# Pacing the first loads, moving one weight load forward, and loading the residual rows into their own tiles, in a hybrid decoder step

## The diff under test

It does five things.

- At the start, the loads of x tiles 5, 6 and 7 alternate with the first three H slabs, where the three tiles stood first. The products follow by turns: one H slab on the first block, then 128 columns of C on the second block (two pieces of 256 columns before). All casts of H are on VectorE (two were on ScalarE).
- `w_pool_up` is loaded ahead of the u products of the second block, whose running sums are GpSimd's, and not behind them.
- In the third block the scalings of tiles 13 to 16 come behind the b products (positions 3, 7, 11, 15) and not at positions 2, 6, 10, 14.
- For the output projection, x is loaded straight into `x_res` by SyncE's queue, tiles 0 to 9 during the gate stage (m = 3 to 7, gated on the stage's progress) and tiles 10 to 16 at its end; the residual addition then works in place. The four rotating buffers go.
- `x_res[:, SG[t], :]` takes the place of `x_res[:, t, :]` everywhere, an order of slots in which those that come free early are used first.

```diff
+    SG = list(range(4, 13)) + [16, 13, 14, 15, 0, 1, 2, 3]
...
-    for t in range(5, 8):
-        x_load(t)
-    for i in range(4, 16):
+    for i in range(3):
+        wf_load(4 + i)
+        x_load(5 + i)
+    for i in range(7, 16):
         wf_load(i)
...
     n_step("a", 4)
     n_step("b", 4, "dve")
-    n_step("a", 5)
-    n_step("b", 5, "dve")
+    wf_cast(H + 0, "dve")
     n_c(4, 4)
-    g_c(0, 0)
-    g_c(1, 0)
-    n_c(5, 5)
...
     for g in range(4):
-        mmg("c", g, 1, 0, 256)
...
-    mmp("h", 3)
+        g_c(g, 0)
+    for j in range(4):
+        mmp("h", j)
+        if j < 3:
+            n_step("a", 5 + j)
+            n_step("b", 5 + j, "dve")
+        for g in range(4):
+            mmg("c", g, 1, 128 * j, 128)
+        for g in range(4):
+            g_c(g, 1, 128 * j, 128)
+        if j < 3:
+            wf_cast(H + j + 1, "dve")
+            n_c(5 + j, 4)
...
     for g in range(1, 4):
         run("d", g, 0)
+    em.dma("pool", wupb[:, :, :], w_pool_up.rearrange("(g d) n -> d g n", d=128), Dwup, writes=[Rwup])
     for g in range(4):
         mmg("u", g, 1)
         g_u(g, 1)
         run("t", g, 1)
     n_step("b", 12)
-    def wup_load():
-        em.dma("pool", wupb[:, :, :], w_pool_up.rearrange("(g d) n -> d g n", d=128), Dwup, writes=[Rwup])
-
-    wup_load()
...
-    NS = {2: {0: "a13", 2: "b13", 4: "a14", 6: "b14", 8: "a15", 10: "b15", 12: "a16", 14: "b16"}}
+    NS = {2: {0: "a13", 3: "b13", 4: "a14", 7: "b14", 8: "a15", 11: "b15", 12: "a16", 15: "b16"}}
...
+    def xr_load(t, gate=()):
+        em.dma("sp", x_res[:, SG[t], :], xtile(t), Dxr[t], reads=list(gate), writes=[Rx[t]])
...
     for m in range(2, 8):
+        if m >= 3:
+            xr_load(2 * m - 6, [Rm[m - 1][0]])
+            xr_load(2 * m - 5, [Rm[m - 1][3]])
...
-    def s5_x(t):
-        if t < NT:
-            em.dma("pool", xin5[t % 4][:, :], xtile(t), Dxin5[t % 4], writes=[Rxin5[t % 4]])
...
-        em.op("dve", "tensor_tensor", dict(out=x_res[:, t, :], in0=psum[:, b0:b0 + 2, :].rearrange("p a b -> p (a b)"),
-                                           in1=xin5[t % 4][:, :], op=ALU.add),
-              reads=[Rps[b0], Rps[b0 + 1], Rxin5[t % 4]], writes=[Rx[t]])
-        s5_x(t + 4)
+        em.op("dve", "tensor_tensor", dict(out=x_res[:, SG[t], :], in0=psum[:, b0:b0 + 2, :].rearrange("p a b -> p (a b)"),
+                                           in1=x_res[:, SG[t], :], op=ALU.add),
+              reads=[Rps[b0], Rps[b0 + 1]], writes=[Rx[t]])
...
-    for t in range(4):
-        s5_x(t)
+    for t in range(10, NT):
+        xr_load(t)
```

More of the change, by code:

```diff
@@ L304, in build_nc @@
     o = C0 + 17408
[L305 to L308, removed]
     xn5 = []
@@ L314, in build_nc @@
     gfb, o = sbt(C0, [128, D], F32)
-    for i in range(2):
-        t_, o = sbt(o, [128, D], F32)
-        xin5.append(t_)
     junk5, o = sbt(o, [128, D], BF16)
@@ L925, in build_nc @@
     n_step("b", 4, "dve")
-    n_step("a", 5)
-    n_step("b", 5, "dve")
+    wf_cast(H + 0, "dve")
     n_c(4, 4)
-    g_c(0, 0)
-    g_c(1, 0)
-    n_c(5, 5)
[L932 to L937, removed]
-    for g in range(4):
-        mmg("c", g, 1, 0, 256)
[L940 to L954, removed]
-    mmp("h", 3)
+    for g in range(4):
+        g_c(g, 0)
[11 more added lines that the diff above has]
+            n_c(5 + j, 4)
     for t in range(8, 16):
         Rh[t].inherit(*Rsg[H:H + 4])
-    for g in range(4):
-        g_c(g, 1, 256, 256)
     wf_cast(U + 0, "act")
@@ L1140, in build_nc @@
     em.dma("pool", wo_sb[:, :, :], w_o.rearrange("(k p) n -> p k n", p=128), Dwo, writes=[Rwo])
+    Dxr = [em.newsem("dxr%d" % i) for i in range(NT)]
+    def xr_load(t, gate=()):
+        em.dma("sp", x_res[:, SG[t], :], xtile(t), Dxr[t], reads=list(gate), writes=[Rx[t]])
+    for t in range(10):
+        Rx[t].inherit(*Rwp, *Ru, *Rv, *Rt, Rctm, Rctv, Rwgf, *Rxn1, *Rs4[14:])
     for m in range(2, 8):
+        if m >= 3:
+            xr_load(2 * m - 6, [Rm[m - 1][0]])
+            xr_load(2 * m - 5, [Rm[m - 1][3]])
         sl = s4_slots()
@@ L1145, in build_nc @@
         w_done(*sl)
-    Rxin5 = [Res() for _ in range(4)]; Dxin5 = [em.newsem("dxin5%d" % i) for i in range(4)]
     Rxn5 = [Res() for _ in range(4)]
@@ L1151, in build_nc @@
     allpo = [Rpo[k][tb] for k in range(4) for tb in range(5)]
-    for r_ in Rxin5[0:2] + Rxn5:
+    for r_ in Rxn5:
         r_.inherit(*allco)
-    for r_ in Rxin5[2:4] + [Rj5, Rgfb]:
+    for r_ in [Rj5, Rgfb]:
         r_.inherit(*allpo)
-    alls4 = Rs4 + Rwp + Ru + Rv + Rt + Rwf + [Rctm, Rctv, Rwgf] + Rxn1
-    for t in range(NT):
-        Rx[t].inherit(*alls4)
-    def s5_x(t):
-        if t < NT:
-            em.dma("pool", xin5[t % 4][:, :], xtile(t), Dxin5[t % 4], writes=[Rxin5[t % 4]])
+    for t in range(10, NT):
+        Rx[t].inherit(*(Rs4 + Rwp + Ru + Rv + Rt + Rwf + [Rctm, Rctv, Rwgf] + Rxn1))
     def s5_a(t):
@@ L1180, in build_nc @@
             s5_a(k)
-            st5[k] = norm_stat(x_res[:, k, :], Rx[k], junk5, Rj5)
+            st5[k] = norm_stat(x_res[:, SG[k], :], Rx[k], junk5, Rj5)
         if k >= 1:
@@ L1185, in build_nc @@
             em.op("dve", "reciprocal", dict(out=rs, in_=ms), reads=[Rms], writes=[Rrs])
-            em.op("dve", "scalar_tensor_tensor", dict(out=xn5[t % 4][:, :], in0=x_res[:, t, :], scalar=rs, in1=gfb[:, :],
+            em.op("dve", "scalar_tensor_tensor", dict(out=xn5[t % 4][:, :], in0=x_res[:, SG[t], :], scalar=rs, in1=gfb[:, :],
                                                       op0=ALU.mult, op1=ALU.mult),
@@ L1193, in build_nc @@
         for tb in range(5):
-            Ract[fl][tb].inherit(*allpo, Rgfb, Rj5, *Rxin5[2:4])
+            Ract[fl][tb].inherit(*allpo, Rgfb, Rj5)
     Rsg6 = [Res(), Res()]; Rxn6 = [Res() for _ in range(4)]; Rj6 = Res()
     for r_ in Rsg6 + Rxn6 + [Rj6]:
-        r_.inherit(*allco, *Rxin5[0:2], *Rxn5)
+        r_.inherit(*allco, *Rxn5)
     Rwfo = [Res(), Res()]; Dwfo = [em.newsem("dwfoa"), em.newsem("dwfob")]
@@ L1261, in s6_out @@
               lambda k, half, wi=wi: wfo[wi][:, k, half * 512:(half + 1) * 512], [Rwfo[wi]], nf)
-        em.op("dve", "tensor_tensor", dict(out=x_res[:, t, :], in0=psum[:, b0:b0 + 2, :].rearrange("p a b -> p (a b)"),
-                                           in1=x_res[:, t, :], op=ALU.add),
+        em.op("dve", "tensor_tensor", dict(out=x_res[:, SG[t], :], in0=psum[:, b0:b0 + 2, :].rearrange("p a b -> p (a b)"),
+                                           in1=x_res[:, SG[t], :], op=ALU.add),
               reads=[Rps[b0], Rps[b0 + 1]], writes=[Rx[t]])
@@ L1277, in s6_norm_steps @@
                 if 0 <= k - 1 < NT:
-                    st6[k - 1] = norm_stat(x_res[:, k - 1, :], Rx[k - 1], junk6, Rj6)
+                    st6[k - 1] = norm_stat(x_res[:, SG[k - 1], :], Rx[k - 1], junk6, Rj6)
                 t = k - 2
@@ L1282, in s6_norm_steps @@
                     em.op("dve", "reciprocal", dict(out=rs, in_=ms), reads=[Rms], writes=[Rrs])
-                    em.op("pool", "tensor_tensor", dict(out=xn6[t % 4][:, :], in0=x_res[:, t, :], in1=rs.to_broadcast([128, D]), op=ALU.mult),
+                    em.op("pool", "tensor_tensor", dict(out=xn6[t % 4][:, :], in0=x_res[:, SG[t], :], in1=rs.to_broadcast([128, D]), op=ALU.mult),
                           reads=[Rx[t], Rrs], writes=[Rxn6[t % 4]])
@@ L1333, in s7_b @@
         em.op("dve", "tensor_tensor",
-              dict(out=x_res[:, t, cs], in0=x_res[:, t, cs], in1=tt7[i][:, cs], op=ALU.add),
+              dict(out=x_res[:, SG[t], cs], in0=x_res[:, SG[t], cs], in1=tt7[i][:, cs], op=ALU.add),
               reads=[Rtt7[i][h] for h in rr], writes=[Rx[t]] if t != LAST else [Rxl[h0]])
@@ L1343, in s7_c1 @@
         Rms = Res(); Rrs = Res()
-        em.op("act", "activation", dict(out=junk[:, :], in_=x_res[:, t, :], func=AF.Square, scale=1.0 / 32.0, accum_out=ms),
+        em.op("act", "activation", dict(out=junk[:, :], in_=x_res[:, SG[t], :], func=AF.Square, scale=1.0 / 32.0, accum_out=ms),
               reads=[Rx[t]], writes=[Rjunk, Rms])
@@ L1350, in s7_c2 @@
         rs, Rrs = s7rs[t]
-        em.op("dve", "scalar_tensor_tensor", dict(out=x_res[:, t, :], in0=x_res[:, t, :], scalar=rs, in1=gfin[:, :],
+        em.op("dve", "scalar_tensor_tensor", dict(out=x_res[:, SG[t], :], in0=x_res[:, SG[t], :], scalar=rs, in1=gfin[:, :],
                                                   op0=ALU.mult, op1=ALU.mult),
               reads=[Rrs, Rgfin], writes=[Rx[t]])
-        em.dma("sp", ytile(t), x_res[:, t, :], Dyo[t % 8], reads=[Rx[t]], final=True)
+        em.dma("sp", ytile(t), x_res[:, SG[t], :], Dyo[t % 8], reads=[Rx[t]], final=True)
     for k in range(NT):
@@ L1374, in last_sq @@
         cs = slice(h * 512, (h + 1) * 512)
-        em.op("act", "activation", dict(out=junk[:, cs], in_=x_res[:, LAST, cs], func=AF.Square, scale=1.0 / 32.0, accum_out=msl[h]),
```

(5 more changed lines are left out.)

## The program it belongs to

```python
def layer(x, ...):
    hn = rmsnorm(x, g_mix)
    z = hn @ w_in            # columns: u | b | c | h | gate_pool | gate_conv
    pool_out = pool_branch(u)      # window means (2/4/8/16) minus u, per-group linear map, scale
    conv_out = b * conv3(c * h)    # depthwise, causal
    merged = sigmoid(gp) * (pool_out @ w_pool_up) + sigmoid(gc) * (conv_out @ w_conv_out)
    x = x + merged @ w_o
    hn = rmsnorm(x, g_ffn)
    gu = hn @ w_ffn_in
    x = x + (silu(gu[..., :D_FF]) * gu[..., D_FF:]) @ w_ffn_out
    x = x + sigmoid(rmsnorm(x, g_ple) @ w_ple_gate) * (p_l @ w_ple)
    return x
y = rmsnorm(layer(x, ...), g_final)     # D_MODEL 1024, D_FF 2816, POOL_WIDTH = CONV_WIDTH = 512
```

## The kernel as it stood

| | before |
|---|---|
| median of 3 runs | 968.3 us (966.61 to 968.33) |
| profiled execution | 968.34 us, span 966.8 us (core 7, the slowest; cores 956.9 to 966.8) |
| TensorE busy | 938.6 us (97%) |
| VectorE / ScalarE / GpSimd busy | 449.6 / 271.6 / 253.1 us |
| TensorE waits for VectorE | 11.0 us, 11 times |
| TensorE waits for `w_pool_up` | 2.8 us, once |
| mean granted clock of core 7 | 0.989 |

### Its profile

The page is one execution under the profiler, slowest core; times in us unless marked ns, Lnnn a source line. Parts: engine busy times, 40 slices in busy tenths (PEclk is TensorE's granted clock), DMA queues, the critical chain, the costliest instruction groups (busy, mean ns, idle before and its releaser), DMA issues.

```text
span 966.8 us, 14989 instructions; the slowest of 8 cores (956.9 to 966.8 us)
## 1 busy us (share of the span) xinstructions
PE 938.6 (97%) x4984; PEld 456.4 (47%) x4984; DVE 449.6 (47%) x558; ACT 271.6 (28%) x548; POOL 253.1 (26%) x294
## 2 busy tenths in 40 slices
PE   7799899999999999999999999999999999999995
PEld 5544345544445434444444444444444444444442
DVE  3479754422223248526318225521632362156787
ACT  4563634322222224310110110011011101156444
POOL 1046453443333421010100110010310350038333
PEclk9899999999999999999999999999999999999998
DMA  9925653076222499662142442062926520026433
GB/s 267 316 89 137 100 56 33 14 108 75 28 28 28 54 213 281 117 77 23 16 62 22 65 45 22 1 82 28 150 36 78 63 47 1 1 33 145 139 136 132
DMA packets 138891, 80.93 MB, mean 84 GB/s; under 512 B 118895, under 2 KB 121583, under 8 KB 138800
## 3 DMA queue, kind: packets, MB, share of 16 engines
q0 software_dynamic: 77312, 38.35, 29.2%
q1 hardware_dynamic: 61360, 41.36, 16.3%
q10 hardware_dynamic: 144, 0.26, 0.1%
HBM read 87.71 MB, written 9.50 MB: 101 GB/s over the span
## 4 chain that ended last, share of the span: by engine, by line
PE 89%; DMA 5%; DVE 2%; issue 2%; POOL 1%; ACT 1%; DVEq 0%; POOLq 0%; SPq 0%; ACTq 0%
PE psum L90 89%; DMA t<-xp 3%; DVE t L90 2%; ACT t L90 1%; DMA t<-w_pool_up 1%; POOL t L90 1%; POOL t L118 0%; DVEq L140 0%; DVEq L101 0%; POOLq L140 0%; SPq L118 0%; ACTq L101 0%; POOLq L101 0%; POOLq L117 0%; SPq L117 0%
## 5 line engine op out<-in xcount | busy, mean ns | idle before, releaser
L90 PE MATMUL psum<-t,t 128*128 128x512 bf16 (+2 forms) x4856 | 928.9, 354 | 15.8 <-DVE t L90 11.0
L90 PEld LDWEIGHTS psum<-t,t 128*128 128x128 bf16 x4856 | 446.8, 99 | 497.6 <-issue 24.5
L90 DVE TENSOR_TENSOR t<-psum,t 128x1024 f32<-128x1024 f32 (+5 forms) x375 | 315.5, 844 | 464.5 <-PE psum L90 421.4
L90 ACT ACTIVATE t<-psum 128x512 f32<-128x512 f32 (+6 forms) x288 | 149.9, 533 | 575.3 <-PE psum L90 572.4
L90 POOL TENSOR_TENSOR t<-t,t 128x1 f32<-128x1 f32 (+4 forms) x93 | 109.5, 1186 | 232.4 <-DVE t L90 176.4
L118 POOL DMA_DIRECT2D t<-w_ffn_in x44 | 38.8, 890 | 339.7 <-PE psum L90 339.5
L90 ACT ACTIVATE t<-t 128x1024 bf16<-128x1024 f32 (+6 forms) x160 | 97.4, 620 | 80.1 <-DVE t L90 60.8
L90 DVE SCALAR_TENSOR_TENSOR t<-t,t,t 128x512 f32<-128x512 f32 (+3 forms) x84 | 92.9, 1116 | 22.7 <-POOL t L90 9.9
L90 POOL TENSOR_TENSOR t<-t 128x526 f32<-128x526 f32 (+10 forms) x51 | 55.0, 1079 | 89.2 <-ACT t L90 84.1
L90 DVE TENSOR_TENSOR t<-t,t 128x1024 f32<-128x1024 f32 (+3 forms) x20 | 21.6, 1080 | 2.2 <-DVE t L90 0.3
L90 ACT ACTIVATE t<-t,t 128x512 f32<-128x512 f32 (+2 forms) x21 | 14.0, 680 | 25.2 <-DVE t L90 25.2
(11 more groups left out here) (15 smaller groups left out, 19.9 us busy)
## 6 DMA issues: line engine op xcount, KB each, us to landing
t<-w_ffn_in POOLq DMA_DIRECT2D x44, 256.0 KB, 5.4
t<-xp SPq DMA_DIRECT2D x16, 512.0 KB, 12.7
t<-w_in SPq DMA_DIRECT2D x16, 512.0 KB, 14.6
t<-xp POOLq DMA_DIRECT2D x16, 512.0 KB, 5.4
yp<-t SPq DMA_DIRECT2D x16, 512.0 KB, 2.7
t<-w_in POOLq DMA_DIRECT2D x16, 256.0 KB, 5.9
t<-w_ffn_out POOLq DMA_DIRECT2D x4, 1024.0 KB, 10.4
t<-w_o POOLq DMA_DIRECT2D x1, 2048.0 KB, 16.5
```

What stands on the lines that cost most here:

```text
L90: fn = (lambda eng, meth=meth, kw=kw: getattr(eng, meth)(**kw))
```

## Forecast, written ahead of the run

TensorE, busy for 97% of the span, was taken as the bound, so only its idle gaps and half-clock stretches could be won: 4.5 + 3.6 + 2 = 10 us, so 958; predicted 958.5 us, range 954.5 to 963.5.

## Measured

Change in run time: -0.4%.

The changed kernel takes 963.54 us (median), the kernel before 968.33 us beside it: a ratio of 0.996, 95% interval 0.9941 to 0.9978. By the medians that is faster by 4.8 us (the interval is 2.1 to 5.7 us), half of the 10 us forecast and just above the top of the range (963.5). Some executions, here (1015 and 1047 us) and in the experiments, show the cores of one half of the chip at a lower granted clock and a longer time; they are left out of the ratios, the intervals and the times of the experiments. The profiled execution took 965.73 us; its slowest core is core 1 (span 964.2 us), and core 7, from which the rows of before come, went from 966.8 to 962.2 us.

The account below looks back on a forecast made before the run.

Parts of the forecast that it names:

- The `w_pool_up` load, forecast to win 4.5 us: Pooled branch's weights: TensorE's 2.80 us idle before 106.53 and 1.7 us lost at half clock behind it both go.
- issued over 10 us earlier, with room to land: Pooled branch's weight load, now ahead of the second half's running sums in GpSimd's queue; takes away 4.5 us.
- worth nothing: Later scalings of tiles 13 to 16: they move VectorE work off TensorE's path, with no gain counted.
- The start, forecast at 2 us net: H products fill gaps of 1.19 and 1.66 us around tile 5's transposes; clock gain and 128-column cost netted in.
- may recover in part: At the start, the granted clock of 0.66 in 30 to 40 us, 3.4 us lost, partly comes back.
- the 1 to 2.5 forecast: Second block of C at the start: 128 products of 128 columns cost 1 to 2.5 us more than 64 of 256.
- The output projection, forecast at 3.6 us: VectorE's first residual addition no longer waits for x: TensorE's 1.97 us idle and about 1.6 us half clock go.
- The strongest way to end slower: Paced start starves and x loads delay output projection's weights or transposes: 12 us lost against 8 won, 972 us; slower 0.05.
- the paced start: Start by turns, in the slower case: each of four turns waits for its x tile or H slab, clock falling again.

## Review

### Why the prediction was half right

The main cause of the missing half: two of the change's moves gave back what the others won. The changed kernel took 963.5 us, 4.8 less than the kernel before. With the `w_pool_up` load issued in the middle of the running sums and the scalings at their old places, everything else as changed, it took 958.0 us; the forecast was 958.5. The 95% intervals of the two ratios to the kernel before (0.9871 to 0.9929 and 0.9941 to 0.9978) do not overlap.

- **The `w_pool_up` load, forecast to win 4.5 us.** The step that failed is "issued over 10 us earlier, with room to land". The load did land in time, and its 2.80 us wait went. But only its own landing was looked at, not what else was due on the DMA engines then. It was issued 29 us earlier on core 7 (at 65.41 instead of 94.29 us), just ahead of the DMA transposes of tiles 8 to 11, without which the third block cannot start. In flight from 65.4 to about 78 us, it stretched the issue of the second transpose from 1.23 to 6.85 us, and TensorE waited 4.86 us at the third block's start, with 2.9 us lost behind it at half clock (core 7). The load moved early with no other edit made the same wait, 4.92 us, though TensorE came no earlier. Put back behind the running sums, the rest as changed, the kernel took 961.6 us, and no core waited for these transposes. The 4.5 us itself was a little high: the half clock behind the old wait, put at 1.7 us from whole slices, is 1.4 us on TensorE's busy time.
- **The later scalings of tiles 13 to 16, forecast to be "worth nothing".** This step failed too: VectorE was busy for under half of the span, but the scaling of tile 15 is the front of a chain (scaling, transpose, fourth block) that ends on TensorE. Behind the b product the scaling comes later, and VectorE idles 0.93 us for ScalarE in the place it left. In the changed kernel that shows as 0.9 to 1.4 us at the fourth block; probably the longer wait at the third block had already given the chain time. With the load in the middle that longer wait is gone, and TensorE waits 1.45 and 2.28 us; with the scalings put back as well, both of these go, and the time falls from 962.8 to 958.0 us. Putting only the scalings back gave 962.2 us in one run.
- **The start, forecast at 2 us net.** Undersized: the same product came at 62.11 instead of 65.85 us on core 7; over the eight cores the mean went from 65.2 to 62.2, so 3 us. The term that was too small is the clock, which "may recover in part". On core 7 the low clock between 30 and 38 us cost 2.9 us of TensorE's busy time before and nothing after; on the mean of the eight cores the loss there went from 2.2 to 0.6 us. The idle gaps from tile 5's transposes on shrank by only 1.8 us on core 7, as a new wait of 1.52 us for ScalarE came, and tile 4's transposes stood 0.5 us later. What is left for the 128-column products is about 0.5 us (an estimate from these figures), less than the 1 to 2.5 forecast.
- **The output projection, forecast at 3.6 us.** Right: its wait is gone on every core. The x loads into the residual tiles, with no other edit, gave 962.0 us in two runs, more than forecast for them and less than the changed kernel's 963.5; why so much was not tried. The 3.6 us are core 7's; on four other cores there was no such wait, and the clock dip behind it stood on core 7 alone.
- **The strongest way to end slower** named x loads that delay "the weights or transposes of the output projection". Transposes were delayed, but others, some 270 us earlier, and by another load; in the output projection nothing was, and the paced start did not starve.

That the kernel of 958.0 us meets the forecast of 958.5 is in part luck. The 10 us were added up on core 7 alone, the slowest core of one execution. From that execution to one of the kernel of 958.0 us, core 7's span fell by 12.5 us (966.8 to 954.3), and the mean of the eight cores by 6.9 (961.2 to 954.3).

On core 7 the ledger of the changed kernel is: start -3.7, `w_pool_up` -4.2, output projection -3.6 (1.97 and a dip counted as above), a VectorE wait -0.4, against +7.8 and +0.9 for the two transpose waits. That is -3.2 us; TensorE's last product ended 3.6 us earlier (at 952.7 instead of 956.3 us), so the ledger closes within half a microsecond. The span fell by 4.6: the other 1.0 us is in what comes behind TensorE's last product, and was not traced further.

### What to carry to other kernels

Before a load is moved to a time when its own deadline is safe, look at which other transfers are in flight there and who waits for them: here, with TensorE busy for 97% of the span, late 128x1024 transposes cost more than the late weights had (7.8 against 4.2 us on core 7). An operation on an engine with slack is not free to move when its result starts a chain that ends on the busy engine; the average share does not tell, the next consumer does. And a wait that is taken away can uncover a shorter one behind it, so two edits that alone gained about 1 us each (0.7 and 1.3, within the spread of the changed kernel's own times) gained 5.5 together.

### What the runs showed of the hardware

A 1 MB load issued by GpSimd, converting to bf16, held back DMA transposes issued by SyncE though they stand on different queues: one transpose's issue grew from 1.23 to 6.85 us. First the window from 70 to 74 us of the changed kernel, core 7, and its DMA queues in the same window (packets, MB, share of the 16 engines); q0 carries what GpSimd issues, here the load, and q1 what SyncE issues, the transposes and the x loads.

```profile
70.00:74.00 4.00, 4.00 (x21) 1.78 (x19) 3.90 (x7) 0.00 (x0) 0.00 (x0) 1.00 1.04 121
```

```profile
q0 software_dynamic: 235, 0.48, 103.8%
q1 hardware_dynamic: 11, 0.00, 0.5%
```

The DMA engines were busy the whole time (share 1.04) at 121 GB/s, and nearly all of it was the load's. That is what the load does by itself: with the load in the middle and the scalings back, nothing else is in flight from 84 to 86 us on core 7, and the row reads share 1.00 at 129 GB/s.

```profile
84.00:86.00 2.00, 2.00 (x11) 0.92 (x10) 1.90 (x2) 1.80 (x5) 2.00 (x2) 1.00 1.00 129
```

So the transposes were slowed, and no slowing of the load shows: it took 9.0 to 12.1 us to land in the changed kernel, and 9.0 to 12.0 us there. Whether the DMA engines gave the transposes no turn, or their issue was itself held up, these views do not tell.

In the window from 70 to 74 us ScalarE stood still (its busy time is the first 0.00 of the row): before it can overwrite a tile, the transpose must have read it. For one of these it waited 10.4 us on core 1, where in the kernel before it had waited 2.1 us.
